# Where four of the six conditioning vectors are summed: beside the filter spectra, or inside the attention stage

## The edit

The second and third pair of vectors (steps 8 to 23 of before) leave the spectra stage. There only the first third is left: its eight steps keep their places at first and are then spread a little more thinly, in units 0 to 2 of the first order; `finish(1)`, `finish(2)` and their `take` are gone, and `sp_ada` has one buffer.

The four other vectors (kinds 0 to 3: `g1`, `sh2`, `sc2`, `g2`) are summed in the attention stage. There are 32 steps, each of 128 rows of one vector (512 KB), two at the end of each of units 26 to 41 on DVE (1024 wide, one vector at a time). Their loads are issued by ACT, at the end of the unit before: ACT waits for each until the step two before is done. The loads go to the front of `v_near`, the sums to the three buffers of `conv` and, for the last kind, to the rest of `v_near` and `near_row`. After the last unit PE sums all four vectors over the partitions (`whole`), DVE adds them to `ada_row` and `ada_col`, and the stage ends after that. `k_silu` now lives through the whole program.

```diff
 stage_spectra:
-        STEPS = 3 * KT
-        TAP_STEPS = (((0, 0), (0, 0), (0, 1), (1, 2)), ((12, 13), (13, 14), (14, 15), (15, 16)))
-        UNIT_STEPS = (((2, 3), (3, 4)), ((4, 6), (6, 7)), ((7, 8), (8, 10)), ((10, 11), (11, 12)),
-                      ((16, 17), (17, 18)), ((18, 19), (19, 20)), ((20, 21), (21, 22)), ((22, 23), (23, 24)))
+        STEPS = KT
+        TAP_STEPS = ((0, 0), (0, 0), (0, 1), (1, 2))
+        UNIT_STEPS = (((2, 3), (3, 4)), ((4, 5), (5, 6)), ((6, 7), (7, 8)))
...
                     if (o, q) == (0, FT - 1):
-                        finish(0)
-                    if (o, q) == (1, FT - 2):
-                        finish(1)
-            finish(2)
+                        finish()
 stage_mix:
+        wada = v_near[:, 0:8, :].rearrange("p (s a) n -> p s (a n)", s=2)
+        parts = [[conv[:, k, h * HALF:(h + 1) * HALF] for h in range(2)] for k in range(3)]
+        parts.append([v_near[:, 8:10, :].rearrange("p a n -> p (a n)"), near_row[:, :, :].rearrange("p a n -> p (a n)")[:, 0:HALF]])
+        ones = prob[:, 0:P]
...
+        ADA_FIRST, ADA_STEPS = NEAR + 10, 4 * KT
+        ada_steps = lambda n: range(*(min(max(2 * (n - ADA_FIRST + e), 0), ADA_STEPS) for e in range(2)))
...
+            def whole():
+                pe.wait_ge(ones_ok, 1)
+                pe.wait_ge(part_ok, ADA_STEPS)
+                hold(pe, K, s_used, UNITS)
+                hold(pe, K, t_dve, UNITS)
+                pe.wait_ge(c_out, HALVES)
+                for k, bank in ((0, sps), (3, cps)):
+                    for h in range(2):
+                        last = nc.tensor.matmul(bank[:, h, :], ones, parts[k][h], start=True, stop=True)
+                for k in (1, 2):
+                    for c in range(KT):
+                        last = nc.tensor.matmul(tps[:, 0, (k - 1) * KT + c:(k - 1) * KT + c + 1], parts[k][c // 4][:, c % 4 * P:(c % 4 + 1) * P],
+                                                ones[:, 0:1], start=True, stop=True)
+                last.then_inc(whole_mm, 1)
...
             turn_y((UNITS - NEAR) // SLOTS - 1)
+            whole()
...
                 for m in beside[n][early:]:
                     put_c(m)
+                for e in ada_steps(n + 1):
+                    if e == 0:
+                        act.wait_ge(pv_mm, NEAR)
+                    if e >= 2:
+                        act.wait_ge(part_ok, e - 1)
+                    kind, k = divmod(e, KT)
+                    act.dma_start(wada[:, e % 2, :], T["w_ada"][1 + kind // 2, k][:, kind % 2 * D:(kind % 2 + 1) * D]).then_inc(wada_in[e % 2], 16)
                 if n % SLOTS == 1 and n > NEAR + SLOTS:
                     put_y((n - NEAR) // SLOTS - 1)
...
+            def ada_step(e):
+                kind, k = divmod(e, KT)
+                dve.wait_ge(wada_in[e % 2], 16 * (e // 2 + 1))
...
+                    if k == 0:
+                        last = v.tensor_scalar(part, row, K["silu"][:, k:k + 1], None, ALU.mult)
+                    else:
+                        last = v.scalar_tensor_tensor(out=part, in0=row, scalar=K["silu"][:, k:k + 1], in1=part, op0=ALU.mult, op1=ALU.add)
+                last.then_inc(part_ok, 1)
...
                 if n != NEAR - 1:
                     normalise(n)
+                for e in ada_steps(n):
+                    ada_step(e)
+            dve.wait_ge(t_mm, UNITS)
+            v.memset(ones, 1.0).then_inc(ones_ok, 1)
+            dve.wait_ge(whole_mm, 1)
+            for a, bank in ((0, sps), (2, cps)):
+                row = K["ada_row"][:, a:a + 2, :]
+                v.scalar_tensor_tensor(out=row, in0=bank[:, :, :], scalar=1.0, in1=row, op0=ALU.add, op1=ALU.add).then_inc(taken, 1)
+            col = K["ada_col"][:, 2 * KT:4 * KT]
+            v.tensor_tensor(col, tps[:, 0, 0:2 * KT], col, ALU.add).then_inc(taken, 1)
+            dve.wait_ge(taken, 3)
```

More of the change, by code:

```diff
@@ L288, in _, with finish @@
         def _(pe):
-            def finish(third):
-                pe.wait_ge(ada_ok, KT * (third + 1))
+            def finish():
+                pe.wait_ge(ada_ok, KT)
                 for e in range(2):
-                    k = 2 * third + e
-                    row = k % 3 == 2
-                    if third:
-                        pe.wait_ge(ada_out, 2 * third)
-                    if row:
-                        for h in range(2):
-                            last = nc.tensor.matmul(ps[:, 2 * e + h, :], ones[:, :], ada[:, third % 2, e * D + h * HALF:e * D + (h + 1) * HALF],
-                                                    start=True, stop=True)
-                    else:
-                        for c in range(KT):
-                            last = nc.tensor.matmul(ps[:, 2 * e, c:c + 1], ada[:, third % 2, e * D + c * P:e * D + (c + 1) * P],
-                                                    ones[:, 0:1], start=True, stop=True)
+                    for c in range(KT):
+                        last = nc.tensor.matmul(ps[:, 2 * e, c:c + 1], ada[:, e * D + c * P:e * D + (c + 1) * P],
+                                                ones[:, 0:1], start=True, stop=True)
                     last.then_inc(ada_mm, 1)
@@ L423, in _ @@
                                         ALU.subtract).then_inc(lo_dve, 1)
-                        for e in range(*TAP_STEPS[o][lt // 2]):
-                            ada_step(e)
+                        if o == 0:
+                            for e in range(*TAP_STEPS[lt // 2]):
+                                ada_step(e)
                 for q in range(FT):
@@ L430, in _ @@
                     for j in range(2):
-                        for e in range(*UNIT_STEPS[n][j]):
-                            ada_step(e)
+                        if n < len(UNIT_STEPS):
+                            for e in range(*UNIT_STEPS[n][j]):
+                                ada_step(e)
                         dve.wait_ge(odd_ok, 2 * n + j + 1)
@@ L441, in _ @@
                     if (o, q) == (0, FT - 1):
-                        take(0)
-                    if (o, q) == (1, FT - 2):
-                        take(1)
-            take(2)
+                        take()
 def stage_qkv(nc, S, K, T):
@@ L1000, in conv_sides @@
                                        op0=ALU.mult, op1=ALU.add).then_inc(conv_ok, 1)
+            def ada_step(e):
+                kind, k = divmod(e, KT)
+                dve.wait_ge(wada_in[e % 2], 16 * (e // 2 + 1))
+                if k == 0:
+                    for stored, count in ([(conv_stored[kind], HY_TILES // 3)] if kind < 3 else [(x, KT // 2) for x in near_stored]):
+                        dve.wait_ge(stored, 16 * count)
+                else:
+                    dve.wait_ge(part_ok, e)
+                spans = [(parts[3][h], slice(h * HALF, (h + 1) * HALF)) for h in range(2)] if kind == 3 else [(conv[:, kind, :], slice(0, D))]
+                for part, cut in spans:
+                    row = wada[:, e % 2, cut]
+                    if k == 0:
+                        last = v.tensor_scalar(part, row, K["silu"][:, k:k + 1], None, ALU.mult)
+                    else:
+                        last = v.scalar_tensor_tensor(out=part, in0=row, scalar=K["silu"][:, k:k + 1], in1=part, op0=ALU.mult, op1=ALU.add)
+                last.then_inc(part_ok, 1)
             dve.wait_ge(small_in, 32)
@@ L2666, in build @@
         keep("ada_row", [P, 4, HALF])
+        keep("silu", [P, KT])
         early = ExitStack()
```

37 lines of the change are left out of this document (14 added, 23 removed).

## The program it belongs to

```python
ada = jax.nn.silu(c) @ w_ada[l] + b_ada[l]
sh1, sc1, g1, sh2, sc2, g2 = jnp.split(ada[:, None, :], 6, axis=-1)

u = x * (1.0 + sc1) + sh1
proj = u @ w_in[l]
...
y_h = hyena_mixer(p_h, hy_conv_w[l], ..., hy_bias[l])
y_a = attention_mixer(p_qkv, positions)
...
x = layer_norm(DN_ALPHA * x + (1.0 + g1) * (merged @ w_out[l]), ln1_g[l], ln1_b[l])

u2 = x * (1.0 + sc2) + sh2
f = peer(u2, peer_wq[l], peer_keys[l], peer_u[l], peer_v[l])
x = layer_norm(DN_ALPHA * x + (1.0 + g2) * f, ln2_g[l], ln2_b[l])
```

## Where the time went without the edit

| | us |
|---|---|
| median of 3 runs | 3793.19 |
| lowest, highest | 3788.23, 3796.49 |
| the profiled execution | 3788.98 |
| its span in the profile | 3787.2 |
| setup, from the span's start | to about 29 |
| spectra | about 29 to 202 |
| projection | about 202 to 450 |
| attention | about 450 to 858 |
| all that follows | about 858 to 3787 |

### Profiler output for the unedited kernel

The page is one execution under the profiler, slowest core; times in us unless marked ns, Lnnn a source line. Parts: engine busy times, 40 slices in busy tenths (PEclk is TensorE's granted clock), DMA queues, the critical chain, the costliest instruction groups (busy, mean ns, idle before and its releaser), DMA issues. The chain is left out here.

```text
span 3787.2 us, 52545 instructions
## 1 busy us (share of the span) xinstructions
PE 3571.6 (94%) x18752; PEld 3150.2 (83%) x18752; DVE 2574.6 (68%) x5862; ACT 1290.5 (34%) x2637; POOL 1295.8 (34%) x806
## 2 busy tenths in 40 slices
PE   6889899997989799999999999999899999999997
PEld 4679788886767588999999999999788888888886
DVE  6663044435654454899997878888488777778876
ACT  1110132221133211322226888888322222222222
POOL 1133122212322012477762222222044454555521
PEclk9899999998999899999999999999999999999999
DMA  6741222217652221578876999999988888888873
GB/s 257 298 137 40 90 76 87 94 58 267 206 192 102 78 67 59 201 267 277 275 240 198 281 277 288 277 281 284 262 299 304 302 302 302 311 311 307 309 261 117
DMA packets 495797, 818.07 MB, mean 216 GB/s; under 512 B 289062, under 2 KB 304199, under 8 KB 489832
## 3 DMA queue, kind: packets, MB, share of 16 engines
q1 hardware_dynamic: 113112, 365.58, 27.6%
q0 software_dynamic: 84096, 318.80, 24.0%
q10 hardware_dynamic: 298384, 131.09, 14.4%
HBM read 673.77 MB, written 141.59 MB: 215 GB/s over the span
## 5 line engine op out<-in xcount | busy, mean ns | idle before, releaser
L2378 POOL DMA_INDIRECT va_rows<-in_vtab,k_pick x256 | 457.8, 1788 | 551.4 <-DVE k_big L2545 425.5
L79 PE MATMUL va_fps<-va_vt_h,va_c_h 128*128 128x512 f32 x1536 | 602.2, 392 | 23.8 <-DVE va_vt_l L2523 13.2
L80 PE MATMUL va_fps<-va_vt_l,va_c_h 128*128 128x512 f32 x1536 | 601.1, 391 | 0.0
L81 PE MATMUL va_fps<-va_vt_h,va_c_l 128*128 128x512 f32 x1536 | 600.9, 391 | 0.0
L2545 DVE SCALAR_TENSOR_TENSOR k_big<-va_rows,va_coef,k_big 128x1024 f32<-128x1024 f32 x254 | 317.5, 1281 | 68.8 <-DMA va_rows<-in_vtab,k_pick 68.6
L79 PEld LDWEIGHTS va_fps<-va_vt_h,va_c_h 128*128 128x128 f32 x1536 | 290.7, 189 | 86.0 <-issue 8.6
L2195 ACT ACTIVATE ga_first<-ga_first,ga_gs 128x128 f16<-128x128 f16 x1152 | 355.9, 392 | 0.0
L80 PEld LDWEIGHTS va_fps<-va_vt_l,va_c_h 128*128 128x128 f32 x1536 | 290.8, 189 | 60.5
L81 PEld LDWEIGHTS va_fps<-va_vt_h,va_c_l 128*128 128x128 f32 x1536 | 290.5, 189 | 60.7
L2471 ACT ACTIVATE va_vt_h<-k_edge 128x1024 fp32r<-128x1024 f32 x128 | 135.7, 1060 | 563.3 <-PE va_fps L81 351.0
L2256 DVE TENSOR_SCALAR ga_second<-ga_iota,k_sel 128x128 f16<-128x128 f16 x768 | 198.1, 261 | 106.7 <-PE ga_ps L2157 100.6
(11 more groups left out here) (356 smaller groups left out, 8776.6 us busy)
## 6 DMA issues: line engine op xcount, KB each, us to landing
k_ut<-in_utab SPq DMA_DIRECT2D x128, 512.0 KB, 4.2
k_edge<-in_vtab SPq DMA_DIRECT2D x128, 512.0 KB
scratch_ahead<-k_gelu_a ACTq DMA_DIRECT2D x128, 384.0 KB, 2.6
k_edge<-scratch_ahead SPq DMA_DIRECT2D x128, 384.0 KB
k_edge<-scratch_gates SPq DMA_DIRECT2D x128, 384.0 KB
hy_tab<-in_tab POOLq DMA_DIRECT2D x64, 512.0 KB, 5.4
k_wada<-in_w_ada SPq DMA_DIRECT2D x24, 1024.0 KB, 8.4
scratch_gates<-k_edge ACTq DMA_DIRECT2D x32, 768.0 KB
```

Of the source, the lines that this page charges most:

```text
L79: nc.tensor.matmul(out, w[0], x[0], start=first, stop=False)
L80: nc.tensor.matmul(out, w[0], x[1], start=False, stop=False)
L81: return nc.tensor.matmul(out, w[1], x[0], start=False, stop=last)
L2378: nc.gpsimd.indirect_dma_start(got[:, q % SLOTS_G, :], None, vrows, picked(K, q)).then_inc(got_in[q % SLOTS_G], 16)
```

## Measured

Run time stayed within half a per cent, up by 0.26%.

| | us |
|---|---|
| before, median of 20 runs | 3788.95 (3785.43 to 3796.49) |
| after, median of 20 runs | 3799.54 (3793.02 to 3809.46) |
| after / before | 1.0026, 95% interval 1.0020 to 1.0033 |
| after, the profiled execution (its span) | 3800.04 (3798.2) |

The change makes the kernel 10.6 us slower, a difference that 20 runs of each tell from none. It is 5.5 us more than the net of 5.1 that the prediction had worked out. The absolute forecast of 3798.3 is only 1.2 off because two errors cancel: the three runs of before that were shown had a median 4.2 above that of the twenty.

What follows compares the result with a forecast made beforehand. PE was taken as the bound, with idle time in the spectra and none in the attention. Saving 20.9 us and paying 26.0 gave 5.1 slower; from the median 3793.19 that made 3798.3 us, range 3785 to 3812.

Steps and rivals of the forecast that it cites:

- First order and `take`: Spectra: PE's waits for spectra and slow starts shrink, saving 10.3 us; the wait at `take` for DVE shrinks, saving 1.1.
- Taps, first unit, sums of the second third and tables: Spectra's second order: 4.5 us saved on scaled taps, 0.7 in the first unit, 4.3 on sums and a table wait.
- the spectra give less: Rival, chance 0.12: table and spectrum traffic bounds the spectra's units, saving 12 us in place of 20.9; 3807 us.
- The third third's sums save nothing: Spectra's end: removing these sums saves nothing more, since the stage ends with the last spectrum store in either kernel.
- ACT's wait: Attention: loads waiting for DVE delay `put_y`, so PE's transposes wait 3.6, 5.6 and 5.6 us, plus 0.6 in unit 25.
- first rival (loads late): Attention, chance 0.22: new loads land too late for DVE's steps; at 8.4 us landing PE loses 18 us, 3816 us.
- The shared ports: Attention, units 33 and 37: POOL's product holds DVE's last normalising operation, 2.13 us for 0.26; without holding, 4 us less.
- The size of a DMA: Attention loads: by the rule of 1 MiB a DMA, the halved 512 KB loads would land later than half a whole.
- Slow starts: Attention: slow matmuls after PE's three long waits cost 4.9 us, bounds 0 and 5.7.
- The stage's end: Attention's end: PE's `whole` and DVE's last additions end the stage 4.7 us later, from 4 to 6.
- The exponentials' chain: Attention: DVE's steps delay copy, mask and maximum, and ACT's exponentials that PE needs; 1 us for all sixteen units.
- What follows is unchanged: Stages after the attention: they start later by the net and have the same work, so no cost was counted.

Runs made afterwards that it cites:

- e6: The changed kernel with 224 unused bytes a partition behind silu, so later tiles lie 256 bytes further on, not 32: 3795.40 us, ratio 1.0016 to before.
- e8: The changed kernel with the first pair's eight sums in the spectra at the places of before: 3800.94 us, ratio 1.0031 to before.
- e1: The changed kernel with ACT putting the turned results away (`put_y`) before it issues the next two loads: 3779.44 us, ratio 0.9973 to before.
- e10: e1 with 224 unused bytes behind silu, and DVE told three times, not once, of finished sums at the attention's end: 3776.70 us, ratio 0.9964 to before.
- e11: e2 with 224 unused bytes a partition behind silu: 3772.87 us, ratio 0.9959 to before.
- e2: The changed kernel with the four later vectors not summed at all, only the spectra's part left: 3773.26 us, ratio 0.9958 to before.
- e7: e1 with the first pair's eight sums moved to the second order's units, their products with ones behind the last unit: 3777.96 us, ratio 0.9972 to before.

## Looking back

### Why the prediction was right or wrong

**Right in direction and mechanism, too low in the net**: 5.1 forecast, 10.6 measured in the medians, 11.0 between the two profiled executions. By the means of the marks over all kernels the attention costs 28.3 and the spectra give 21.8. That is 6.5, only 1.4 off the forecast; the other 4 us of the 10.6 are of the stages that the change doesn't touch. The steps in turn:

- *First order and `take`*, 10.3 + 1.1 = 11.4. PE's first taps of the second order start at 116.42 in before and at 105.97 after: 10.45, or 11.06 if one counts that PE began the spectra 0.61 later in after (30.25 to 29.64). I had forecast no wait over 1.5; there is one of 2.16, in this execution and in e6. I had placed the return of a wait at the load of the step; the load was hidden, and the store that frees the buffer was not. No slow start follows this gap. What part of the 10.3 the thinner spread has, e8 shows only by its place.
- *Taps, first unit, sums of the second third and tables*, 4.5 + 0.7 + 4.3 = 9.5. What is left of the 21.6 is 11.15. The four tap waits of the second order are 0.37, 0.29, 0.27 and, behind the turn, 0.35. The rival "the spectra give less" fell with it: 21.6 for 20.9 (21.8 on the means), with one table wait of 1.0. That a single pair came within 0.7 is in part luck, since the marks of the eight kernels scatter over 5.5.
- *The third third's sums save nothing*: borne out as part of the sum, not measured alone.
- *ACT's wait*, 14.8 + 0.6 from 3.6, 5.6 and 5.6. Measured 4.66, 5.72 and 5.72, with 0.19 and 0.58 in two other units: 16.9. The two long ones came out to 0.1. The short one was mis-sized by 1.1: DVE stood 0.98 for its rows there before it began the two sums,

```profile
683.14 2.68 DVE L1022 SCALAR_TENSOR_TENSOR at_conv<-at_v_near,k_silu,at_conv 128x1024 f32<-128x1024 f32 x2 [0.98 <-DMA at_v_near<-in_w_ada]
```

 and so the first rival (loads late) held in small. DVE waited for rows at three other steps (0.49, 0.88 and 1.03), none of them ahead of one of the long waits. So it did not decide: the new loads took 4.9 us to land on the median from 650 to 770, below the 5.8 from which I had it decide, although more than the 3.5 of the earlier trace rows. Undoing the wait (e1) took 18.3 us from the attention.
- *The shared ports*, on which the 5.6 rested: DVE's short operation ended at 726.33 and POOL's product at 726.29, and the sums followed at once. The rule of the Trainium skill, page "SBUF — State Buffer", section "SBUF: two separate sides", and the trace agree on the short operation. Whether the sums themselves would be held the trace can't show, since they began when POOL had ended.
- *The size of a DMA*: the Trainium skill, page "DMA: Bandwidth & Descriptors", section "Bandwidth", asks for 1 MiB or more, and the change moved halves of that. In the attention the halves landed in 4.9 us at some 50% DMA load; in the spectra the wholes took 8.4 in before at 83%, and 10.4 in after at 82%. No run has both sizes under one load, so the rule is neither shown nor refuted. The waits for rows moved PE's wait only at the first of the three, by 1 us.
- *Slow starts*, 4.9. By the products behind the three gaps 1.7, 2.2 and 1.8: 5.7, the upper bound given. I had priced them by the length of the wait alone; the rows at 1753 and 1760 above show that this price also differs from one execution to the next.
- *The stage's end*, 4.7. From the last transposes to the next stage it was 7.3 and is 12.0: 4.7 to the tenth. e10 shows that 2.3 of it was avoidable.
- *The exponentials' chain*, 1. The attention lost 28.4, and 16.9 + 5.7 + 4.7 are 27.3, so 1.1 is left for it; no run measures it alone.
- *What follows is unchanged*: of the 5.9 by which the profiled difference (11.0) exceeds mine (5.1), 2.4 are the attention's, 1.9 the projection's and 2.3 the later stages', less 0.7 for the spectra. The step holds for the projection: its 1.9 is a stretch of slow products in this one execution. For the later stages it is open. Their 2.3 lies within the scatter of 2924.5 to 2935.3, but before, at 2926.4, is near the low end, and the twelve other kernels have 2929.6 on the mean. The medians of 20 runs differ by 4 us more than the two stages' means, but their interval runs from 7.6 to 12.5. That speaks for a small cost there and doesn't prove it, and no mechanism for it is shown.
- *The median*: 3793.19 from three runs stood for a kernel that over 20 has 3788.95. I had added 4.2 for it, which hid the error of 5.5 in the net.

### What to carry to other kernels

When work is moved beside an engine that is never idle, look less at the room on the engine that does the work than at each queue into which its small instructions are put. A DMA issue that waits for one engine stops everything behind it on its own. Here a copy put ahead of two such issues was worth 20 us, about all that the move gave in the spectra. The copy that PE waits for belongs ahead of any issue that can wait; with that (e1, e10) the same move is 9 to 12 us faster than the kernel before, by the medians. Two of the terms that were read from a timeline start to start came out to about a tenth (5.6 for 5.72, 4.7 for 4.7), and a third, 3.6, came out at 4.66 because a load was late. A median of three runs was 4 us off. And one profiled execution of each kernel gives a stage's length only to a few us, so a difference of that size is first looked for in other executions of the same code.

### What the runs showed of the hardware that was not expected

The short waits of PE have no fixed price. At one place of the stage ahead of the gates a wait of 2.79 was followed by some 7 slow products in e11, 11 in e2 and 17 in after, and one of 2.99 by none in before, with the same instructions. This one place makes up 2.6 us between two executions.

Work taken off PE can give nothing: e7 took 16 products away from the turn of the orders and found 3.7 us of waits for DVE in their place. A gap of 2.16 us at 90.99 was followed by products 0.47 and then 0.39 long, at the full clock, where one of 4.66 was followed by eight of 0.57 to 0.78. And a step that stood behind the landing of a store (4.29) and not of its own load set the longest wait left in the changed kernel's spectra.
